# Splitting the norm tiles at the first seam: four buffers, two engines, and one attention step moved

**Trace summary.** One profiled execution on the slowest core, in us unless ns is written; L12 is line 12 of the kernel. 1 busy time (PEld: TensorE's weight loads), 2 busy tenths in 40 slices (PEclk: granted clock), 3 DMA queues, 4 the chain that ended last, 5 costly groups with the idle time before them and its releaser, 6 DMA issues.

```text
span 2516.0 us, 39537 instructions
## 1 busy us (share of the span) xinstructions
PE 2433.8 (97%) x16058; PEld 2215.0 (88%) x16058; DVE 1151.4 (46%) x1990; ACT 861.0 (34%) x1234; POOL 1225.3 (49%) x766
## 2 busy tenths in 40 slices
PE   8999989899999999999999999899999999999998
PEld 6999967688789788999999888788888979999998
DVE  6799568756521422534444316443543142223223
ACT  5323345654532423222222434132234243121213
POOL 5456422533365646434344658344445565444544
PEclk9999989899999999999999999999999999999999
DMA  6229775353255543444444332555552223322222
GB/s 179 91 71 328 253 194 133 91 155 109 72 164 160 175 150 99 136 139 133 132 138 123 87 98 85 165 154 159 154 159 84 79 75 118 91 78 85 77 83 72
DMA packets 413923, 322.46 MB, mean 128 GB/s; under 512 B 86752, under 2 KB 370336, under 8 KB 412592
## 3 DMA queue, kind: packets, MB, share of 16 engines
q1 hardware_dynamic: 406656, 292.07, 40.0%
q0 software_dynamic: 5936, 26.69, 2.7%
q10 hardware_dynamic: 1152, 1.18, 0.1%
HBM read 258.78 MB, written 61.10 MB: 127 GB/s over the span
## 4 chain that ended last, share of the span: by engine, by line
PE 87%; DVE 5%; POOL 2%; ACT 2%; issue 2%; DMA 2%; SPq 1%; POOLq 0%; DVEq 0%; ACTq 0%
PE ps L259 26%; PE ps L261 26%; PE ps L260 26%; PE ps L757 1%; PE ps L773 1%; DVE sa L715 1%; PE ps L1637 1%; PE ps L1631 1%; PE ps L1612 1%; POOL wlo L253 1%; PE ps L744 1%; PE ps L747 1%; DVE fbuf L345 1%; SPq L1581 1%; DMA bt<-dBT 1%
## 5 line engine op out<-in xcount | busy, mean ns | idle before, releaser
L253 POOL TENSOR_TENSOR wlo<-raw,whi 128x1024 fp32r<-128x1024 f32 x332 | 806.9, 2434 | 763.2 <-ACT whi L249 761.6
L259 PE MATMUL ps<-hB,whi 128*128 128x320 f32 (+1 forms) x1792 | 534.6, 298 | 4.0 <-POOL lB L1803 3.2
L260 PE MATMUL ps<-lB,whi 128*128 128x320 f32 (+1 forms) x1792 | 531.4, 297 | 0.0
L261 PE MATMUL ps<-hB,wlo 128*128 128x320 f32 (+1 forms) x1792 | 531.4, 297 | 0.0
L249 ACT ACTIVATE whi<-raw 128x1024 fp32r<-128x1024 f32 x332 | 346.9, 1053 | 521.0 <-PE ps L261 393.7
L1305 DVE TENSOR_TENSOR fb<-ps,ab 128x512 f32<-128x512 f32 (+2 forms) x156 | 83.6, 536 | 867.1 <-PE ps L261 788.0
L259 PE MATMUL ps<-hA,whi 128*128 128x512 f32 x896 | 357.5, 399 | 3.4 <-DVE xA L1316 1.8
L259 PE MATMUL ps<-rh,whi 128*128 128x320 f32 (+2 forms) x1032 | 343.9, 333 | 10.5 <-DVE xA L1316 5.4
L260 PE MATMUL ps<-lA,whi 128*128 128x512 f32 x896 | 350.7, 391 | 0.0
L261 PE MATMUL ps<-hA,wlo 128*128 128x512 f32 x896 | 350.4, 391 | 0.0
L259 PEld LDWEIGHTS ps<-hB,whi 128*128 128x128 f32 x1792 | 341.1, 190 | 6.8 <-POOL lB L1803 3.7
(11 more groups left out here) (315 smaller groups left out, 3502.7 us busy)
## 6 DMA issues: line engine op xcount, KB each, us to landing
raw<-in_ffn_w_gate SPq DMA_DIRECT2D x88, 512.0 KB, 4.0
raw<-in_ffn_w_up SPq DMA_DIRECT2D x88, 512.0 KB, 3.8
raw<-in_ffn_w_down SPq DMA_DIRECT2D x88, 512.0 KB, 3.3
raw<-in_ssm_w_glu SPq DMA_DIRECT2D x32, 512.0 KB, 3.9
raw<-in_ab_w_in SPq DMA_DIRECT2D x20, 512.0 KB, 4.5
raw<-in_ab_w_out SPq DMA_DIRECT2D x16, 512.0 KB, 3.9
bt<-dBT SPq DMA_DIRECT2D x16, 512.0 KB, 3.9
tm<-dT SPq DMA_DIRECT2D x16, 512.0 KB, 4.2
```

Source lines behind the costliest of these rows:

```text
L253: pool.tensor_tensor(wlo[:, slot(t), :], raw[:, t % 2, :], whi[:, slot(t), :].bitcast(F32), ALU.subtract).then_inc(sem("w_lo"), 1)
L259: pe.matmul(out, wh, rh, start=first, stop=False)
L260: pe.matmul(out, wh, rl, start=False, stop=False)
L261: return pe.matmul(out, wl, rh, start=False, stop=last)
```

**Starting point.**

- median of 3 runs: 2518.35 us (2518.02 to 2519.06)
- profiled execution: 2517.76 us, span 2516.0 us
- TensorE matmul busy: 2433.8 us, 97% of the span
- VectorE, ScalarE, GpSimd busy: 1151.4, 861.0, 1225.3 us
- mean granted TensorE clock: 0.987

**Reference program.**

```python
out = jnp.concatenate([att, sg], axis=-1).astype(h.dtype) @ w_out      # att: stick-breaking attention
xp = xp + mp                                                           # residual
xp = xp + swiglu(rmsnorm(xp, norm_ffn[layer]), ffn_w_gate[layer], ffn_w_up[layer], ffn_w_down[layer])

def rmsnorm(x, g):
    xf = x.astype(jnp.float32)
    y = xf * lax.rsqrt(jnp.mean(xf * xf, axis=-1, keepdims=True) + RMS_EPS)
    return (y * g.astype(jnp.float32)).astype(x.dtype)

def swiglu(h, w_gate, w_up, w_down):
    return (jax.nn.silu(h @ w_gate) * (h @ w_up)) @ w_down
```

**Modification.** All 8 norm tiles of half A (q = 0) are made in the second slot, ahead of that slot's scans on VectorE (`ne`), through four buffers (two of `nf`, two of `nsq`). The low parts of the odd tiles are made by VectorE, each after the next tile, those of the even ones by GpSimd, with a semaphore for each engine (`m_lo`, `m_lov`). The first gate slot has no attention step; the step goes into the up slot behind it, and there TensorE does it after the matmul group (`late`). All later attention steps come one slot later.

```diff
@@ slots @@
         rms_slot(1, 0)
-        norm_soon(1, 0, 1, 4)
         new_slot(at=some_steps())
-        new_slot(at=some_steps())
+        new_slot(at=some_steps(), ne=tiles_of(1, 0, KD)[0])
...
                 if (layer, half) == (0, 0):
-                    work["at"] = some_steps()
+                    if not (gate and n == 0):
+                        work["at"] = some_steps()
+                    work["late"] = [0] if kind == "pair" and n == 0 else []
@@ ScalarE @@
-                for q, f in S["n0"] + S["nt"]:
+                for q, f in S["ne"] + S["n0"] + S["nt"]:
...
-                        act.activation(hh[half][:, cols_of(half, f, s, n)], nf[:, u_ % 2, 0:n], ACT.Copy).then_inc(sem("m_hi"), 1)
+                        act.activation(hh[half][:, cols_of(half, f, s, n)], norm_at(q, f), ACT.Copy).then_inc(sem("m_hi"), 1)
...
+        def norm_at(q, f):
+
+            n = HCH[NORMS[q][1]][NORMS[q][2]][1]
+            if q == 0:
+                return (nf, nsq)[f % 4 // 2][:, f % 2, 0:n]
+            return nf[:, f % 2, 0:n]
+
+        def lo_on_dve(q, f):
+            return q == 0 and f % 2 == 1
+
+        LO_TILES = [(q, f) for q in sorted(SPLIT_NO) for f in range(KD)]
+
+        def lo_made(eng, q, f):
+
+            upto = LO_TILES[:LO_TILES.index((q, f)) + 1]
+            on_dve = sum(lo_on_dve(*t) for t in upto)
+            if len(upto) > on_dve:
+                eng.wait_ge(sem("m_lo"), len(upto) - on_dve)
+            if on_dve:
+                eng.wait_ge(sem("m_lov"), on_dve)
+
-        def norm_lo(pool, q, f):
+        def norm_lo(eng, q, f):
...
-                pool.wait_ge(sem("m_hi"), u_ + 1)
-                pool.tensor_tensor(hl[half][:, o], nf[:, u_ % 2, 0:n], hh[half][:, o].bitcast(F32), ALU.subtract).then_inc(sem("m_lo"), 1)
+                eng.wait_ge(sem("m_hi"), u_ + 1)
+                eng.tensor_tensor(hl[half][:, o], norm_at(q, f), hh[half][:, o].bitcast(F32), ALU.subtract
+                                  ).then_inc(sem("m_lov" if lo_on_dve(q, f) else "m_lo"), 1)
@@ GpSimd @@
-                for q, f in S["n0"]:
-                    norm_lo(pool, q, f)
+                for q, f in S["ne"] + S["n0"]:
+                    if not lo_on_dve(q, f):
+                        norm_lo(pool, q, f)
@@ VectorE, norm_mid @@
-                u_ = KD * SPLIT_NO[q] + f
-                if u_ >= 2:
-                    dve.wait_ge(sem("m_lo"), u_ - 1)
-                out = nf[:, u_ % 2, 0:n]
+                at, back = LO_TILES.index((q, f)), 4 if q == 0 else 2
+                if at >= back:
+                    lo_made(dve, *LO_TILES[at - back])
+                out = norm_at(q, f)
@@ VectorE, mid_dve @@
+                for q, f in S["ne"]:
+                    norm_mid(dve, q, f)
+                    if f and lo_on_dve(q, f - 1):
+                        norm_lo(dve, q, f - 1)
+                for q, f in S["ne"][-1:]:
+                    norm_lo(dve, q, f)
                 for i in at:
                     at_dve(dve, i, 0)
@@ TensorE @@
-                        pe.wait_ge(sem("m_lo"), KD * SPLIT_NO[q] + j + 1)
+                        lo_made(pe, q, j)
...
-                for i in at:
+                for i in at if not S["late"] else []:
                     at_pe(pe, i)
...
+                for i in at if S["late"] else []:
+                    at_pe(pe, i)
```

More of the change, by code:

```diff
@@ L803, in group @@
             return len(G) - 1
-        WORK = ("at", "mi", "ms", "zf", "sq", "n0", "nt", "pl", "pre", "prx", "pst", "hs", "sl", "st", "sx", "sc", "sd", "sy", "sv", "so", "sz", "sg", "yg", "ys", "os", "ot", "oo", "fin", "fst")
+        WORK = ("late", "ne", "at", "mi", "ms", "zf", "sq", "n0", "nt", "pl", "pre", "prx", "pst", "hs", "sl", "st", "sx", "sc", "sd", "sy", "sv", "so", "sz", "sg", "yg", "ys", "os", "ot", "oo", "fin", "fst")
         def new_slot(groups=(), **kw):
```

**Effect.** Run time stayed within half a per cent, up by 0.28%.

The changed kernel is slower: 2524.95 us (median of 12 runs, 2522.19 to 2528.47) against 2517.97 us (median of 12, 2516.64 to 2519.87), a ratio of 1.0028 with a 95% interval of 1.0021 to 1.0036. The profiled execution took 2522.19 us, 4.4 us more than the one of before; it is the fastest of its kernel.

What follows compares the result with a forecast made beforehand. Matmuls bound the whole span, VectorE's chain the first seam. Gate end 470.5 instead of 474.23, less 2.1 us, leaves 1.6; plus 1 for clock, minus 1 for scores: about 2 us gained, 2516.3 us, range 2511.5 to 2520.0.

Steps and rivals of the forecast that it cites:

- the moved attention step: Attention step moved from ahead of the first gate group to after the up group; about 2.1 us of TensorE wherever it stands.
- The terms of the first seam: Between output projection and first gate group: earlier gate end, moved step, clock gain and scores' wait, about 2 us gained together.
- 3.7: First gate group's end, after the last low part near 470: near 470.5 instead of 474.23 us.
- another 1 for the clock: First seam: another 1 us may be gained because TensorE's clock is up again earlier.
- the scores behind it wait: Next slot's step, directly behind the late step: its scores wait for ScalarE's reads, 1.02 us each; 1 us loss taken.
- the gate group wait for the split tiles: First seam: TensorE may not start the first gate group until norm tiles are split, a chain running through VectorE.
- The strongest other side: VectorE, scanning only after all tiles, stays behind several slots, TensorE waiting each time: 2524 us; slower by over 0.2%: chance 0.08.
- hold each other up: First seam: two VectorE tiles took 1.41 us alone, 2.39 us beside GpSimd; two GpSimd subtractions 3.25 us.
- the four moved ones: Four norm-tile subtractions moved to VectorE, estimated 0.7 us each, relieving GpSimd of 1.25 us each.

**Why the prediction was wrong.**

The forecast was 2516.3 us, some 2 us faster, by a sum over the first seam alone; the kernel came out at 2524.95 us, 0.28% slower.

**The main cause is outside the seam.** The kernel's work is a list of slots, each with a few matmul groups or one attention step. The change leaves the first gate slot without an attention step, so the attention ends one slot later. The output projection of the other half of the frames is placed by counting from there, and falls behind pair 14 (a gate and an up group) and not ahead of it. Its norm tiles then land in gate and up slots, where they come behind the eviction of the slot's group, on VectorE or on ScalarE. GpSimd and ScalarE take their work in order and stand at these tiles' low and high parts, while those of the weights that TensorE needs next stand behind them. TensorE waits 5.04 us for one slab of weights, and the first 14 of the 24 matmuls behind the wait start 0.36 to 0.56 us before the next one, at the lower of the clock's two levels (1.2 and not 2.4 GHz; in the 8 us from 876 the mean granted clock was 0.74). The down slot behind the wait took 9.16 us from its first matmul to that of the next slot; with the tiles moved out of the way the same slot took 6.24 us, so the clock cost up to 2.9 us more. That is up to 8.0 us; the old kernel waited 2.6 us in the same stretch for VectorE's evictions, and the measured difference over the stretch is 4.74 us.

Shown three times: the old kernel with only the projection and what hangs on it placed later took 2522.66 us (ratio 1.0020) and had the same wait, 5.05 us; the changed kernel with the projection put back took 2518.85 us (1.0002) and had none; the changed kernel with the projection left late but 12 norm tiles moved into later down slots took 2516.75 us (0.9996) and had none. Which of the two queues, GpSimd's or ScalarE's, would be enough by itself was not tested: in the trace ScalarE had the high part of the awaited slab ready only 0.3 us before GpSimd came free for its low part.

**The step that failed** is the limit of the sum. The prediction treated the moved attention step as work of the same cost "wherever it stands", and put the one slot's delay of all later steps at nothing, without a reason. It cost 4.74 us in the profiled executions, and the old kernel with this delay of the projection alone took 2522.66 us. In this kernel a slot number is also what later work is placed by. The kernel's list was enough to see that the block moves: it is set 10 slots behind the slot in which the steps run out. What the move costs is seen only in the traces.

**The terms of the first seam** (between half A's output projection and its first gate group) were nearly right, and their sum was small, as forecast. From the start of the last output group to the start of the up group, whose matmuls follow the gate group's, the changed kernel took 27.2 us (440.93 to 468.14); the old one took 31.5 us to the start of the attention step that follows its gate group (442.53 to 474.07). That is 4.3 us gained, where 3.7 and another 1 for the clock had been written down; the two were not measured apart. Of it the moved step takes back 2.3 us (473.58 to 475.90; 2.1 forecast), and the scores behind it wait 1.70 us for ScalarE's reads (1 forecast). About 0.3 us is left. The prediction also let the gate group wait for the split tiles. In the old kernel it hardly waited for any (0.3 us, in one weight load): TensorE stood 5.7 us for ScalarE, which came to its reads only behind the high parts of four tiles, and 1.5 us for a product of VectorE, both in the attention step ahead of the group. In the changed kernel the group starts 9 us earlier and waits 4.3 us for low parts. From 486 us to the last attention step, near 716 us, TensorE's waits for the products of VectorE grew from 2.5 to 3.4 us, and the stretch from the last output group on ended 0.8 us slower (273.91 us against 273.09); in the kernel with the 12 tiles moved into down slots, which has the same first seam, it took 272.94 us. So 2 us of gain were forecast and none is shown: in the changed kernel with the projection put back the ratio is 1.0002, with an interval (0.9993 to 1.0011) that holds both a small gain and a small loss.

**The strongest other side** named in the prediction had the right time (2524 us) by the wrong mechanism: VectorE behind for several slots. TensorE did wait longer for its products, by 0.9 us in all, in as many waits; that is an eighth of the loss of 7 us.

**VectorE and GpSimd** hold each other up as forecast: a norm tile took 0.74 us on VectorE alone and 1.76 us beside a subtraction of GpSimd, a subtraction on VectorE 0.68 and 1.34 us. The Trainium skill, SBUF — State Buffer, section "Who interferes with whom", says that a VectorE instruction with two inputs in SBUF contends with a GpSimd instruction that reads SBUF. The trace agrees: the longer time, 1.76 us, is about 0.74 plus most of a subtraction of 1.26 us, and the GpSimd subtraction beside it took 1.72 us. So a subtraction that VectorE takes over is not free for either engine; what the four moved ones gave by themselves was not measured.

**What stays open.** The profiled executions differ by 4.4 us, the medians by 7. The changed kernel's runs lie further apart (2522.19 to 2528.47 us) than the 12 runs of before in the same comparison (2516.64 to 2519.87), and its profile is of the fastest. The other 2.6 us are in no trace here. That the late place varies more from run to run is one way to read it; the 29 runs of the old kernel beside the experiments lie as far apart (2514.43 to 2523.94) without it, so no run shows it.

**What to carry to other kernels.**

Where work is placed by counting slots, a step that is left out of one slot moves everything that is counted from its end: list the slots of both kernels and compare where each later block falls, before adding up the place that was edited. An engine that takes its work in order is a queue for all its users; a low-priority product that waits for a late input there holds up the next weights, so put such products into slots where their input comes early, on every engine that makes a part of them. And when the waits of a seam have several releasers close behind one another, taking away the longest can give back little: here 11.4 us of waits became 10.8.

**What the runs showed of the hardware.**

A 5.04 us wait of TensorE cost more than itself: the matmuls of 512 columns behind it started 0.43 us apart, as at 1.2 GHz, where they start 0.23 us apart at full clock, and the slot behind took 9.16 instead of 6.24 us. The 2.6 us of waits in the old kernel at the same seam were in three pieces of up to 1.6 us, and the granted clock stayed at 1.00 there (836 to 860 us). The Trainium skill, TensorE: Matmul & The Clock Gate, section "HAM oscillation — how this bites in real kernels", describes the same thing with waits for transfers: the clock falls during the wait and the work behind it starts at the lower one. The trace agrees, with another engine as the one waited for.

A copy of 128x512 to the matmul type on VectorE took 0.43 us alone (475.68 us) and 2.56 us where GpSimd was at a 2.35 us subtraction (871.67 us), in the changed kernel.
